# Shared weight buffers and early first tiles for the dense stages of a hybrid two-layer step

### What is the reference?

```python
def run_trunk(x, ...):                      # 1024 prompt tokens and 8 x 8 sample tokens, D = 1024, float32
    for layer in range(2):
        xn = rmsnorm(x, W['norm_mix'][layer])
        if layer == 0:
            p = xn @ W['ev_w_in'][0]
            ...                             # gated softmax attention and an RWKV-7 recurrence
            mix = jnp.concatenate([o_a, o_b], axis=-1) @ W['ev_w_out'][0]
        else:
            p = xn @ W['od_w_in'][0]
            ...                             # causal convolution, SiLU, chunked gated delta rule
            mix = o_c @ W['od_w_out'][0]
        x = x + mix
        xn = rmsnorm(x, W['norm_ffn'][layer])
        h, buf = causal_dwconv(ffn_conv[layer], xn @ W['ffn_w_up'][layer], W['ffn_conv_w'][layer])
        h = h + W['ffn_conv_b'][layer]
        u, gt = jnp.split(h, 2, axis=-1)
        x = x + (jax.nn.silu(gt) * u) @ W['ffn_w_down'][layer]
    return rmsnorm(x, W['norm_out'])        # and the new states
```

### What does the change do?

The weight buffers `ws`, `wh`, `wl` become one set (`Weights`), taken at the right side of SBUF and kept over several stages. A stage fetches the first two weight tiles of the next one at its end, and GpSimd splits one or both of them there. The parts of x are signalled per tile instead of per group. All norm gains are loaded in the first stage. In `fox_sample` two tiles move into the room of `xT`, so the return of `xT` is issued after the last sequence, and `project_back` waits for it before its first addition.

```diff
 def project_back(...):
-        ws = ph.sb("ws", [P, 2, KD, P])
...
+        W = C["W"]
+        ws, wh, wl = W.ws, W.wh, W.wl
+        READY = 2
+        asked, W.asked = W.asked, W.asked + 16
...
             tiles(sp, body)
+            for b in range(2):
+                sp.wait_ge(low, KD + b + 1)
+                sp.dma_start(ws[:, b], after_v[:, :, b * D_FF:b * D_FF + P]).then_inc(W.w_in[b], 16)
...
-            pool.sem_inc(low, 2)
+            pool.sem_inc(low, 2 + READY)
...
             tiles(pool, body)
+            pool.wait_ge(W.w_in[0], asked + 16)
+            pool.wait_ge(summed, KD * G + G)
+            pool.tensor_copy(wh[:, 0], ws[:, 0]).then_inc(high, 1)
+            pool.wait_ge(high, KD + 1)
+            pool.tensor_tensor(wl[:, 0], ws[:, 0], wh[:, 0], ALU.subtract).then_inc(low, 1)
...
-                    pe.wait_ge(m_low, g + 1)
                     for k in range(KD):
+                        if isinstance(c, int) and c == 0:
+                            pe.wait_ge(m_low, g * KD + k + 1)
...
+            if x_in:
+                dve.wait_ge(x_in, 16)

 def conv_up(...):
             def body(i, first):
                 if first:
-                    split(i, 0)
+                    for r in range(ready, 2):        # ready: 1 in the feed-forward, 2 in the other
+                        split(i, r)
                     squares()
-                    split(i, 1)
...
+            if after is not None:
+                for b in range(2):
+                    ...                              # waits, then the split of the next stage's tile b
...
-                    if first and r == 0:
-                        pe.wait_ge(x_low, g + 1)
                     for k in range(KD):
+                        if first and r == 0:
+                            pe.wait_ge(x_low, g * KD + k + 1)
...
-                act.dma_start(g_sb[:], gain.rearrange("(k p) -> p k", p=P)).then_inc(g_in, 16)
...
-            act.wait_ge(g_in, 16)
             for g, (c0, w_) in enumerate(GROUPS):
                 for k in range(KD):
-                    ins = act.activation(xh[:, k, c0:c0 + w_], ...)
-                ins.then_inc(x_high, 1)
+                    act.activation(xh[:, k, c0:c0 + w_], ...).then_inc(x_high, 1)
...
-                dve.wait_ge(x_high, g + 1)
                 for k in range(KD):
-                    ins = dve.scalar_tensor_tensor(xl[:, k, c0:c0 + w_], ...)
-                ins.then_inc(x_low, 1)
+                    dve.wait_ge(x_high, g * KD + k + 1)
+                    dve.scalar_tensor_tensor(xl[:, k, c0:c0 + w_], ...).then_inc(x_low, 1)

 def fox_sample(...):
-        kT = ph.sb("kT", [P, NU, HALF * P])
+        room = Carve(back[0])
+        kT = room(NU, HALF * P)
...
-        F = ph.sb("F", [NB * H, NK])
+        F = room(NK)[:NB * H]
...
+            for b in range(2):                       # SyncE, behind the last key load
+                sp.dma_start(W.ws[:, b], after_v[:, :, b * P:(b + 1) * P]).then_inc(W.w_in[b], 16)
...
+            for b in range(2):                       # GpSimd, at its end; the same stands in gdn_sample
+                pool.wait_ge(W.w_in[b], asked + 16)
+                pool.tensor_copy(W.wh[:, b], W.ws[:, b]).then_inc(w_high, 1)
+                pool.wait_ge(w_high, b + 1)
+                pool.tensor_tensor(W.wl[:, b], W.ws[:, b], W.wh[:, b], ALU.subtract)
...
-                if i == 1:
+                if i == NB - 1:
+                    act.wait_ge(scored, NB)
                     act.dma_start(back[0], back[1]).then_inc(returned, 16)
...
-            act.wait_ge(returned, 16)

 def front(...):
+                for q, src in enumerate(gains):      # SyncE, ahead of the third weight chunk
+                    sp.dma_start(C["gains"][:, q, :], src.rearrange("(k p) -> p k", p=P)).then_inc(gains_in, 16)
```

More of the change, by code:

```diff
@@ L142, in __call__, with __enter__, front @@
         raise AssertionError(("no room", shape))
-def front(nc, C, x, gain, xT, xh, xl, w, cw, n, dst, mu, mixed, keep):
+class Weights(Phase):
+    def __enter__(self):
+        super().__enter__()
+        self.ws, self.wh, self.wl = (
+            self.ctx.enter_context(self.nc.sbuf_tensor(f"{self.name}_{n}", [P, 2, KD, P], dt, side="right"))
+            for n, dt in (("ws", F32), ("wh", F32R), ("wl", F32R)))
+        self.w_in = [self.sem(f"w_in{b}") for b in range(2)]
+        self.asked = 0
+        return self
+def front(nc, C, x, gain, xT, xh, xl, w, cw, n, dst, mu, mixed, keep, gains):
     with Phase(nc, "p") as ph:
@@ L173, in front @@
         w0_in = [ph.sem(f"w0_in{q}") for q in range(PIECES)]
+        gains_in = ph.sem("gains_in")
         (made, g_in, w_in, w0_high, w0_low, turned, stored, scaled, x_high, x_low, squared, meaned, rooted, zeroed,
@@ L236, in _ @@
             sp.dma_start(keep[0], keep[1]).then_inc(moved, 16)
+            with nc.allow_non_contiguous_dma(reason="a gain per partition"):
+                for q, src in enumerate(gains):
+                    sp.dma_start(C["gains"][:, q, :], src.rearrange("(k p) -> p k", p=P)).then_inc(gains_in, 16)
             sp.dma_start(mu_sb[:], mu.partition_broadcast(P)).then_inc(mu_in, 16)
@@ L243, in _ @@
             sp.wait_ge(moved, 48)
+            sp.wait_ge(gains_in, 16 * len(gains))
         @block.gpsimd
@@ L691, in _, with project_back @@
                 act.wait_ge(out[b], 16 * N // NACC * n + 16)
-def project_back(nc, name, srcs, mh, ml, w, xT, stored=None):
+def project_back(nc, C, name, srcs, mh, ml, w, xT, after, stored=None, x_in=None):
     with Phase(nc, name) as ph:
         G = len(GROUPS)
-        ws = ph.sb("ws", [P, 2, KD, P])
-        wh = ph.sb("wh", [P, 2, KD, P], F32R)
-        wl = ph.sb("wl", [P, 2, KD, P], F32R)
+        W = C["W"]
+        ws, wh, wl = W.ws, W.wh, W.wl
+        READY = 2
+        asked, W.asked = W.asked, W.asked + 16
         acc = [ph.ps(f"acc{b}", [P, 512]) for b in range(2 * G)]
@@ L707, in project_back, with mix_tile @@
         wv = w.rearrange("(k p) c -> p k c", p=P)
-        def mix_tiles(c0, w_):
+        after_v = after.rearrange("(k p) c -> p k c", p=P)
+        def mix_tile(k, c0, w_):
             n = KD // len(srcs)
-            return [(slice(s * n, (s + 1) * n), src[:, :, c0:c0 + w_]) for s, src in enumerate(srcs)]
+            return srcs[k // n][:, k % n, c0:c0 + w_]
         def tiles(eng, body):
-            with eng.Fori(0, KD // 2) as j:
+            with eng.Fori(1, KD // 2) as j:
                 for b in range(2):
@@ L730, in _ @@
         def _(pool):
-            pool.sem_inc(low, 2)
+            pool.sem_inc(low, 2 + READY)
+            pool.sem_inc(high, READY)
             def body(c, b, j):
-                pool.wait_ge(w_in[b], j * 16 + 16)
+                pool.wait_ge(w_in[b], j * 16)
                 pool.wait_ge(summed, c * G + G)
@@ L756, in body @@
                     mm.then_inc(summed, 1)
+            body(0, 0, 0)
+            body(1, 1, 0)
             tiles(pe, body)
@@ L761, in _ @@
             for c0, w_ in GROUPS:
-                for k, src in mix_tiles(c0, w_):
-                    ins = act.copy(mh[:, k, c0:c0 + w_], src)
-                ins.then_inc(m_high, 1)
+                for k in range(KD):
+                    act.copy(mh[:, k, c0:c0 + w_], mix_tile(k, c0, w_)).then_inc(m_high, 1)
         @block.vector
@@ L769, in _ @@
             for g, (c0, w_) in enumerate(GROUPS):
[L770 to L773, removed]
+                for k in range(KD):
+                    dve.wait_ge(m_high, g * KD + k + 1)
+                    dve.tensor_tensor(ml[:, k, c0:c0 + w_], mix_tile(k, c0, w_), mh[:, k, c0:c0 + w_], ALU.subtract)\
+                        .then_inc(m_low, 1)
+            if x_in:
+                dve.wait_ge(x_in, 16)
             def body(c, b, j):
@@ L779, in body, with conv_up @@
                     dve.tensor_tensor(x, acc[G * b + g][:, :w_], x, ALU.add).then_inc(added, 1)
+            body(0, 0, 0)
+            body(1, 1, 0)
             tiles(dve, body)
-def conv_up(nc, C, name, xT, gain, xh, xl, rstd, w, taps, given, cw_sb, prev, tail, dst=None, wd=None, kept=None):
+def conv_up(nc, C, name, xT, g_sb, xh, xl, rstd, w, ready, taps, given, cw_sb, prev, tail, dst=None, wd=None, kept=None,
+            after=None):
     ffn = wd is not None
@@ L805, in conv_up @@
     with Phase(nc, name) as ph:
-        ws = ph.sb("ws", [P, 2, KD, P])
-        wh = ph.sb("wh", [P, 2, KD, P], F32R)
-        wl = ph.sb("wl", [P, 2, KD, P], F32R)
+        W = C["W"]
+        ws, wh, wl = W.ws, W.wh, W.wl
+        asked = W.asked
+        if after is not None:
+            W.asked += 16
         hp = ph.sb("hp", [P, 2, T1 + SEQ])
@@ L830, in conv_up @@
         diag = conv.rearrange("p b t -> p (b t)")[:, :N * P].rearrange("p (a t) -> p a t", t=P)
-        g_sb = ph.sb("g", [P, KD])
         ms = ph.sb("ms", [P, N])
@@ L840, in conv_up @@
              "d_in", "d_high", "d_low", "down", "added", "zeroed", "pace", "tap_step"))
```

(85 more changed lines are left out.)

### What did one profiled run look like?

One profiled execution on the slowest core, in us unless ns is written; L12 is line 12 of the kernel. 1 busy time (PEld: TensorE's weight loads), 2 busy tenths in 40 slices (PEclk: granted clock), 3 DMA queues, 4 the chain that ended last, 5 costly groups with the idle time before them and its releaser, 6 DMA issues. The chain is left out here.

```text
span 4314.6 us, 64516 instructions
## 1 busy us (share of the span) xinstructions
PE 3725.1 (86%) x23773; PEld 3538.1 (82%) x23773; DVE 2314.8 (54%) x4068; ACT 1030.3 (24%) x1872; POOL 1314.6 (30%) x1034
## 2 busy tenths in 40 slices
PE   8998588865777879999999799857885899999997
PEld 8998477844655779999998799757884899999996
DVE  3155688535551246556565666237764166565654
ACT  2000233126763121111111222013541111111113
POOL 4222233213212334333332233223433233232321
PEclk9999699866888989999999999877886999999997
DMA  5254221022017221111110222222323111111111
GB/s 178 78 159 159 74 60 26 7 72 63 24 30 283 85 42 56 34 53 34 53 34 22 60 90 81 85 71 60 82 55 90 34 59 34 53 34 53 35 43 50
DMA packets 372296, 290.74 MB, mean 67 GB/s; under 512 B 100815, under 2 KB 338703, under 8 KB 371781
## 3 DMA queue, kind: packets, MB, share of 16 engines
q1 hardware_dynamic: 318952, 214.50, 17.2%
q10 hardware_dynamic: 48060, 57.33, 3.9%
q0 software_dynamic: 5120, 16.78, 1.1%
HBM read 216.46 MB, written 74.06 MB: 67 GB/s over the span
## 5 line engine op out<-in xcount | busy, mean ns | idle before, releaser
L982 PE MATMUL fup_acc<-ffn_high,fup_wh 128*128 128x364 f32 (+1 forms) x2112 | 699.3, 331 | 44.9 <-POOL fup_wl L906 40.6
L983 PE MATMUL fup_acc<-ffn_low,fup_wh 128*128 128x364 f32 (+1 forms) x2112 | 697.9, 330 | 0.0
L984 PE MATMUL fup_acc<-ffn_high,fup_wl 128*128 128x364 f32 (+1 forms) x2112 | 695.7, 329 | 0.0
L982 PEld LDWEIGHTS fup_acc<-ffn_high,fup_wh 128*128 128x128 f32 x2112 | 400.2, 189 | 47.2 <-POOL fup_wl L906 39.7
L1163 DVE TENSOR_TENSOR trunk_xT<-fup_dn,trunk_xT 128x364 f32<-128x364 f32 x528 | 282.8, 536 | 255.8 <-PE fup_dn L1014 255.8
L983 PEld LDWEIGHTS fup_acc<-ffn_low,fup_wh 128*128 128x128 f32 x2112 | 400.2, 189 | 0.0
L984 PEld LDWEIGHTS fup_acc<-ffn_high,fup_wl 128*128 128x128 f32 x2112 | 400.0, 189 | 0.0
L1012 PE MATMUL fup_dn<-fup_gh,fup_dh 128*128 128x364 f32 (+1 forms) x1056 | 347.1, 329 | 0.0
L1013 PE MATMUL fup_dn<-fup_gl,fup_dh 128*128 128x364 f32 (+1 forms) x1056 | 346.1, 328 | 0.0
L1014 PE MATMUL fup_dn<-fup_gh,fup_dl 128*128 128x364 f32 (+1 forms) x1056 | 345.5, 327 | 0.0
L335 PE MATMUL p_acc<-p_wh,even_in_high 128*128 128x296 f32 (+1 forms) x936 | 281.4, 301 | 10.2 <-DVE even_in_low L374 7.5
(11 more groups left out here) (772 smaller groups left out, 8770.2 us busy)
## 6 DMA issues: line engine op xcount, KB each, us to landing
fup_ws<-in_ffn_w_up SPq DMA_DIRECT2D x88, 512.0 KB, 3.9
fup_ds<-in_ffn_w_down SPq DMA_DIRECT2D x22, 1024.0 KB, 5.9
fs_kp<-in_cache_fox_k SPq DMA_DIRECT2D x64, 256.0 KB, 5.6
fs_vp<-in_cache_fox_v POOLq DMA_DIRECT2D x64, 256.0 KB, 5.7
ev<-p_o ACTq DMA_DIRECT2D x104, 148.0 KB, 1.8
p_ws<-in_ev_w_in SPq DMA_DIRECT2D x12, 1184.0 KB, 7.0
qkv<-gqkv_conv ACTq DMA_DIRECT2D x24, 544.0 KB, 2.7
gqkv_ws<-in_od_w_in SPq DMA_DIRECT2D x24, 512.0 KB, 4.1
```

The source lines that it names most:

```text
L982: pe.matmul(ps, wh[:, b, k], xh[:, k, c0:c0 + w_], start=(k == 0), stop=False)
L983: pe.matmul(ps, wh[:, b, k], xl[:, k, c0:c0 + w_], start=False, stop=False)
L984: mm = pe.matmul(ps, wl[:, b, k], xh[:, k, c0:c0 + w_], start=False, stop=(k == KD - 1))
```

### How long did it take before?

| what | value |
| --- | --- |
| time, median of 3 runs | 4323.81 us (4317.79 to 4332.73) |
| the profiled execution's own time | 4316.29 us |
| its span | 4314.6 us |
| TensorE matmuls busy | 3725.1 us (86%) |
| VectorE busy | 2314.8 us (54%) |
| ScalarE busy | 1030.3 us (24%) |
| GpSimd busy | 1314.6 us (30%) |
| bytes moved | 290.74 MB, mean 67 GB/s |
| mean granted clock of TensorE | 0.904 |

### What happened to the run time?

Change in run time: -1.5%.

The changed kernel took 4252.17 us (median of 4 runs, 4247.27 to 4261.41) against 4321.61 us before (median of 4 runs): the medians are 69 us apart. The ratio on record is 0.9846, 95% interval 0.9831 to 0.9861, which makes it about 66 us. It was forecast at 4262 us, between 4242 and 4288. The profiled execution took 4247.27 us, its span is 4245.6 us (4314.6 before). TensorE's matmuls are busy 3726.1 us, as before (3725.1): the work is the same, only idle time went.

What follows compares the result with a forecast made beforehand. TensorE was taken to bound the five dense stages, running without a gap once started, with waits at their starts; 23 + 31 + 14 - 8 + 8 - 6 = 62 us, so 4262 us from 4323.81, between 4242 and 4288.

Steps and rivals of the forecast that it cites:

- The waits at the starts: Starts of output projections, feed-forwards, convolved projection: 3 to 4 us left of each wait, saving about 23, 31 and 14 us.
- What is given back: Three convolution stages: TensorE waits in its second tile for sums of squares begun after the low parts; 8 us off.
- that tile's pace: First weight tile of a stage: goes at about the pace of the low parts, near TensorE's own.
- The 0.51 us each: Stage starts: time of one low part of x, read as 12.26/24 us; a start needs one high and one low.
- The return of x: Sample attention: with the return issued after the last sequence, the 12.3 us key wait shrinks by about 8 us.
- The costs: GpSimd's splits at the sample stages' ends, which may hold their ends and slow VectorE, and the gains' load: 6 us.
- The slower side that was named: Splits and late return hold sample-stage ends and first additions, gains' load stalls the weight queue: 4345 us; slower 0.02.

### Why was the prediction right?

The kernel got faster by 69 us between the medians (4321.61 to 4252.17 us), about 66 us by the ratio of 0.9846, because two things went together: the first weight tiles are there when a dense stage begins, and its products start with the first tile of x. With the parts of x signalled by groups again the saving fell to about 40 us (ratio 0.9908); with the weights late again it fell to about 18 us (0.9959); and the late return of x alone gave about 15 us (0.9964). So the five starts are worth about 50 us and the return about 15. In the starts the early weights come first: alone they give 40 - 15 = 25 us, and the signals by tile add 66 - 40 = 26 us, but without early weights the signals, with the gains loaded early, give only 18 - 15 = 3, within the intervals nothing.

**The waits at the starts (right).** The forecast took 3 to 4 us as what is left of each wait and a saving of 23 + 31 + 14 us for the two output projections, the two feed-forwards and the convolved projection. The traces show 9.7 + 14.0 = 23.7 us, 17.3 + 11.9 = 29.2 us (23.7 to 6.4 us, and 16.1 to 4.2 us to the first product) and 17.9 - 4.5 = 13.4 us. The 23.1 us that the first feed-forward waited before is not the same in every execution. A cast on GpSimd took 8.53 us there, and 8.93 us in the run with the late return and two tiles moved, where the same start waited 23.2 us; in the run with the late return alone the cast took 1.04 us and the start waited 14.6 us.

**What is given back (too small, and mostly in another place).** The forecast took off 8 us for the three convolution stages: TensorE would wait in its second weight tile for the sums of squares, which start only after the low parts, while the first tile would go near TensorE's own pace. Of the earlier starts 17.3 us became 12.8 at the first down product, 11.9 became 7.8 at the mean squares of the second feed-forward, and the convolved projection came to its mean squares 33.9 us after its start instead of 30.2: 4.5 + 4.1 + 3.7 = 12.3 us. But the waits for the sums of squares grew by 2.3 us only (from 5.7 to 6.2 us in the feed-forwards and from 2.8 to 4.6 us in the convolved projection). The rest was lost in the first tile, which took 22.5, 24.0 and 17.3 us to its last product instead of 17.9, 19.8 and 15.1. The step that was mis-sized is that tile's pace, and two things set it.

One is the low parts. The 0.51 us each was read from a start in which GpSimd subtracted and squared only after them. Now GpSimd does so beside them: two or three of the 24 took 2.0 to 2.7 us, TensorE waited for them, and in the first feed-forward all 24 took 17.79 us, 0.74 us each. With the weights late again GpSimd did neither at that time, and they took 12.25 us. The trace before had the slow pace too, in the second feed-forward, where most of it passed while TensorE waited for weights:

```profile
3443.26 18.64 DVE L1106 SCALAR_TENSOR_TENSOR ffn_low<-trunk_xT,fup_g,ffn_high 128x364 fp32r<-128x364 f32 x24 [7.55 <-ACT ffn_high L1041]
```

The Trainium skill says in "SBUF — State Buffer", "Who interferes with whom", that a VectorE instruction with two inputs in SBUF contends with a GpSimd instruction that reads SBUF for a shared pair of ports, and that the order of issue decides which of them waits. The traces agree that one waits: 12.25 us without GpSimd's two-input work and 17.79 us beside it, and a cast of 8.53 us on GpSimd that came while VectorE made low parts.

The other is TensorE's clock. In the first 9 us of products in the first feed-forward its granted clock was 0.82 before and 0.50, half speed, after (stretch; length; busy us of TensorE, its weight loads, VectorE, ScalarE, GpSimd; clock; DMA share; GB/s):

```profile
1563.53:1572.53 9.00, 9.00 (x45) 9.00 (x46) 0.00 (x0) 0.00 (x0) 3.87 (x2) 0.82 0.20 60
...
1514.11:1523.11 9.00, 7.11 (x21) 6.16 (x22) 9.00 (x12) 9.00 (x19) 3.97 (x2) 0.50 0.64 100
```

Two waits between these products take 1.9 us, and 0.32 of the clock over 9 us is, as an estimate, 2.9 us of full-speed work; this tile was 4.6 us longer. In the second feed-forward the clock went from 0.78 to 0.57, in the convolved projection from 0.83 to 0.64. In the same 9 us of the four other traces it was 0.66 to 0.84, so part of each difference is the spread of executions; only the three starts in the trace after lie below. The forecast had no term for the clock.

**The return of x (right in kind, mis-sized).** The forecast gave 8 us for taking the return, 4.46 MB, out of the stretch in which keys and values are loaded. The sample attention became 20.3 us shorter. The forecast looked at one wait of 12.3 us; all waits for keys together fell from 24.0 to 9.8 us, 14.2 us, and in the stretch of 1340 to 1360 us, where TensorE had stood idle, the granted clock is 1.00 instead of 0.62, full speed instead of mostly half. Alone the late return made the stage 14.1 us shorter in one trace, with the clock at 0.83 there, and 18.4 in another, at 1.00, with two tiles moved as well. What of the last 2 to 6 us belongs to the clock and what to the moved tiles is open.

**The costs (about half of them seen).** 6 us were taken off for GpSimd's splits at the ends of the sample stages and the load of the gains. The first stage's last product came at 413.4 us, 414.1 before, so the gains cost nothing that shows. The delta rule's sample stage was 7.2 us longer in the trace after (71.3 against 64.1), but 67.1 in another kernel with the same splits and 64.1 to 66.8 in three without them. In both traces with the splits two of VectorE's steps ahead of the stage's last transposes are held up beside them, one from 0.68 to 2.83 us and one from 0.16 to 0.88, together 2.9 us. First the step before, then the same after, and GpSimd's split beside it:

```profile
3313.08 0.68 DVE L4360 TENSOR_TENSOR gs_yr<-gs_yr,gs_zt 128x512 f32<-128x512 f32 x1
...
3261.98 3.42 POOL L4230 TENSOR_TENSOR w_wl<-w_ws,w_wh 128x1024 fp32r<-128x1024 f32 x1
3263.11 2.83 DVE L4433 TENSOR_TENSOR gs_yr<-gs_yr,gs_zt 128x512 f32<-128x512 f32 x1
```

So the forecast was right that the splits slow VectorE there, by about 3 us; the rest of the 7.2 us differs between executions. The sample attention shows no such cost: 159.6 and 159.7 us with the splits, 161.0 without. The slower side that was named, the return holding the first additions, did not come: the return was issued at 1402.1 us, landed 13.7 us later, and the first addition, at 1420.79 us, waited for VectorE's own work ahead of it.

23.7 + 29.2 + 13.4 - 12.3 + 20.3 = 74.3, less 7.2 for the sample stage, is 67 of the 69 us. The forecast's 62 differs from it by a return that was 12 us too small, less 4 us too little given back, 2 us too much for the starts and 1 us too little cost. That the total came nearer than the return did is partly luck: the errors went opposite ways.

### What carries over to other kernels?

At the seam of two stages ask for every operand of the first product at once: an early weight tile is worth its wait only down to the next operand's signal, and a finer signal was worth next to nothing (3 us, within the intervals) while the weights were late. A large transfer that nobody needs soon belongs outside the stretch that lives on loads, even if its new place looks more urgent; here it cost some 3 us there when weights were being fetched beside it, and nothing that shows when they were not. Read an engine's pace from a stretch with the neighbours that it will have after the change, and from every start of its kind in the trace: here two of three showed the slower pace. An earlier start is worth less than its wait if the first products then come with gaps and at the lower clock.

### What did the runs show of the hardware?

Subtractions and squares on GpSimd hold up VectorE's work on two inputs in SBUF: a low part of 128 x 364 took 0.6 us, one every 0.51 us, without them, and single ones took 2.0 to 2.7 us beside them. The other way round, GpSimd's cast of 128 x 1024 beside low parts had two outcomes: 1.04 to 1.38 us in seven starts, and 4.00 to 8.93 us in five, where the low parts kept their pace and the cast ended 0.9 us after the last of them. What decides between the two is not shown.

A wait of TensorE costs more than its length: with 12.3 us of waiting in one piece the granted clock of the 20 us around it was 0.62, and it was 1.00 in four traces whose waits for keys there were 0.6 to 1.8 us; in one trace a wait of 2.17 us was followed by a stretch at 0.83, and another of 2.12 us in the same trace was not. Shorter waits at the three convolution stages' starts did not spare the clock: after 3.6 to 5.8 us, with further waits between the first products, it was 0.50 to 0.64 in the first 9 us, and in the five other traces, after waits of 10.1 to 23.2 us and with at most one more, 0.66 to 0.84.
